# Gate prefix sums by scan instructions, a spread hand-over from the first FFN to the mixer, and the first half of w2 asked for in two parts

## The diff under test

The order of the loads in the first FFN is another one: w2's halves are asked for as two parts each (w and v), and a6, a7, a9 and a14 come at other places. At the hand-over the squares of a group no longer wait for all eight residuals, the norms of groups 0 and 1 are worked in halves among the residuals of the next group, the mixer's first eight fills take group 0 of four columns and then group 1, the first four fills have a PSUM bank each, and the column sums of group 2 stand behind the first fill. The gate sums over 768 and 256 tokens and the running maxima over 256 are done by scan instructions where there were ten, eight and sixteen shifted adds or maxima.

```diff
--- before.py
+++ after.py
@@ -456,7 +456,7 @@
 
 def mixer_order():
     F = lambda us: [("F",) + u for u in us]
-    o = [("F", "o", c, g) for c in range(8) for g in range(2)]
+    o = [("F", "o", c, g) for b in range(2) for g in range(2) for c in range(4 * b, 4 * b + 4)]
     out = o[:8] + [("GPX",), ("GPO",)] + o[8:] + F(of_head(0, "qkv")) + F(of_head(1, "qk")) + [("GTX",), ("GTO",)]
 
     out += weave([("D", u, 0, d) for u in range(2) for d in range(2)], F(of_head(0, "x")))
@@ -699,17 +699,17 @@
     G.dma_start(out=T.aw[b % 2][:].rearrange("p k n -> p (k n)"), in_=k.I["w_ada"][b]).then_inc(S.aw[b % 2], 16)
 
 
-def pool_w2_load(k, hf):
+def pool_w2_load(k, hf, quarters):
     G, T, S, I = k.nc.gpsimd, k.T, k.S, k.I
-    for q in range(4):
+    for q in quarters:
         if hf:
 
             G.wait_ge(S.o, 6 * (q + 1))
         G.dma_start(out=T.w2[:, q * 2816:(q + 1) * 2816], in_=I["f1w2"][hf, q]).then_inc(S.w2[q], 16)
 
 
-F1LOADS = ("g0", "a4", "g1", "a5", "w0", "g2", "a6", "a7", "a8", "g3", "a9", "a10", "a11", "g4", "w1", "a12", "a13",
-           "g5", "a14", "a15", "a16", "a17")
+F1LOADS = ("g0", "a4", "g1", "a5", "w0", "a6", "g2", "a7", "v0", "a8", "a9", "g3", "a10", "a11", "g4", "w1", "v1", "a12", "a13",
+           "a14", "g5", "a15", "a16", "a17")
 
 
 def pool_ffn1_loads(k):
@@ -724,7 +724,7 @@
         elif what[0] == "a":
             pool_ada_load(k, n)
         else:
-            pool_w2_load(k, n)
+            pool_w2_load(k, n, (0, 1) if what[0] == "w" else (2, 3))
 
 
 def pool_w2f_load(k, q):
@@ -1020,9 +1020,8 @@
                     if ADA_AT[b] == 21:
                         pe_ada_turn(k, b)
 
-            if hf == 1 and g > 0 and oc == 5:
+            if hf == 1 and g > 0 and oc == 2:
                 pe_norm(k, 3 + g - 1, 512)
-    pe_norm(k, 5, 512)
 
 
 def pe_ffn2(k):
@@ -1096,14 +1095,15 @@
 def pe_fill(k, u):
     T, S, E = k.T, k.S, k.nc.tensor
     n = FILLS.index(u)
-    ps = T.ps[n % 2]
-    if n >= 2:
-        e, c = FILL_AT[FILLS[n - 2]]
+    ps = fill_bank(T, n)
+    if n >= 4:
+        e, c = FILL_AT[FILLS[n - 4 if n < 6 else n - 2]]
         E.wait_ge(S.pa if e == "A" else S.pv, c)
     else:
 
-        E.wait_ge(S.res, 48)
-        E.wait_ge(S.hh, 4 + n)
+        E.wait_ge(S.res, (43, 44, 46, 47)[n])
+    if n in (0, 4):
+        E.wait_ge(S.hh, 4 + n // 4)
     slot, val = RING[("ml", block_of(u))]
     wv = kcview(T.ring[slot], 512)
     E.wait_ge(S.wr[slot], val)
@@ -1129,9 +1129,15 @@
     inst.then_inc(S.pj, 1)
 
 
+def fill_bank(T, n):
+
+    return T.ps[(0, 1, 3, 4)[n] if n < 4 else n % 2]
+
+
 def pe_gates_others(k):
 
     T, S, E = k.T, k.S, k.nc.tensor
+    E.wait_ge(S.res, 48)
     E.wait_ge(S.hh, 6)
     E.wait_ge(S.g_wg, 16)
     pst = T.pst[0][:].bitcast(F32)
@@ -1177,6 +1183,8 @@
     for t in ORDER:
         kind = t[0]
         if kind == "F":
+            if t[1:] == FILLS[1]:
+                pe_norm(k, 5, 512)
             pe_fill(k, t[1:])
         elif kind == "GPX":
             pe_gates_others(k)
@@ -1472,10 +1480,12 @@
 
 
 
-def act_norm_squares(k, j, g, own, res=None):
+def act_norm_squares(k, j, g, own, res=None, parts=range(4), x1=None):
 
     T, S, A = k.T, k.S, k.nc.scalar
-    for i in range(4):
+    for i in parts:
+        if x1 is not None:
+            A.wait_ge(S.res, x1 + 2 * (i + 1))
         sqv = T.sqb[i][:].rearrange("p (c n) -> p c n", c=2)
         if j:
             A.wait_ge(S.nss, 4 * (j - 1) + i + 1)
@@ -1776,8 +1786,7 @@
     act_norm_in(k, 1)
     act_ffn1(k)
     for g in range(3):
-        A.wait_ge(S.res, 24 + 8 * (g + 1))
-        act_norm_squares(k, 3 + g, g, False)
+        act_norm_squares(k, 3 + g, g, False, x1=24 + 8 * g)
         act_norm_root(k, 3 + g, 512)
     act_mixer(k)
 
@@ -1789,24 +1798,27 @@
 
 
 
-def dve_norm_scale(k, j, g, own):
+def dve_norm_scale(k, j, g, own, halves=(0, 1)):
 
     T, S, V = k.T, k.S, k.nc.vector
     V.wait_ge(S.nrt, j + 1)
+    a, b = 4 * halves[0], 4 * halves[-1] + 4
     for x, o, n in xpieces(T, g, own):
-        inst = V.tensor_tensor(T.hh[:, g, :, o:o + n], x[:], T.rstd[j % 2][:, o:o + n].unsqueeze(1).to_broadcast([128, KC, n]), ALU.mult)
-    inst.then_inc(S.nrx, 1)
-
-
-def dve_norm_mod(k, j, g, n, ni):
+        inst = V.tensor_tensor(T.hh[:, g, a:b, o:o + n], x[:, a:b, :], T.rstd[j % 2][:, o:o + n].unsqueeze(1).to_broadcast([128, b - a, n]), ALU.mult)
+    if halves[-1] == 1:
+        inst.then_inc(S.nrx, 1)
+
+
+def dve_norm_mod(k, j, g, n, ni, halves=(0, 1)):
 
     T, S, V = k.T, k.S, k.nc.vector
     V.wait_ge(S.nrx, j + 1)
     w = WHICH[g]
-    for kc in range(KC):
+    for kc in range(4 * halves[0], 4 * halves[-1] + 4):
         inst = V.tensor_scalar(T.hh[:, g, kc, 0:n], T.hh[:, g, kc, 0:n], T.modA[:, ni, kc, w:w + 1], T.modB[:, ni, kc, w:w + 1],
                                ALU.mult, ALU.add)
-    inst.then_inc(S.hh, 1)
+    if halves[-1] == 1:
+        inst.then_inc(S.hh, 1)
 
 
 def dve_norm_half(k, i):
@@ -1901,9 +1913,10 @@
             oc, g = (n // 3, n % 3) if hf == 0 else (n % 8, n // 8)
             dve_residual(k, out, out % 6, oc, g, False, 0)
             out += 1
-            if hf == 1 and g > 0 and oc == 7:
-                dve_norm_scale(k, 3 + g - 1, g - 1, False)
-                dve_norm_mod(k, 3 + g - 1, g - 1, 512, 1)
+            if hf == 1 and g > 0 and oc in (3, 4):
+                dve_norm_scale(k, 3 + g - 1, g - 1, False, (oc - 3,))
+            if hf == 1 and g > 0 and oc in (5, 6):
+                dve_norm_mod(k, 3 + g - 1, g - 1, 512, 1, (oc - 5,))
     dve_norm_scale(k, 5, 2, False)
     dve_norm_mod(k, 5, 2, 512, 1)
 
@@ -1925,12 +1938,9 @@
     X = [t[:, 512:1280] for t in T.FX]
     V.wait_ge(S.g_ex, 1)
     ch.inc(V.tensor_tensor(X[0], X[0], mu, ALU.mult))
-    src, sft, dst = 0, 1, 1
-    while sft < 768:
-        ch.wait()
-        ch.inc(V.tensor_tensor(X[dst], X[src], T.FX[src][:, 512 - sft:1280 - sft], ALU.add))
-        src, dst, sft = dst, 3 - dst, 2 * sft
-    P = T.FX[src]
+    ch.wait()
+    ch.inc(V.tensor_tensor_scan(X[1], T.onesf[0:64, 0:1].to_broadcast([64, 768]), X[0], 0.0, ALU.mult, ALU.add))
+    P = T.FX[1]
     ch.wait()
     ch.inc(V.tensor_copy(T.g1[:, 1:2], P[:, 1279:1280]))
     ch.wait()
@@ -1962,12 +1972,9 @@
 
     T, S, V, ch = k.T, k.S, k.nc.vector, k.vv
     V.wait_ge(S.g_lo, 1)
-    src, sft, dst = 0, 1, 1
-    while sft < 256:
-        ch.inc(V.tensor_tensor(T.FO[dst][:, 128:384], T.FO[src][:, 128:384], T.FO[src][:, 128 - sft:384 - sft], ALU.add))
-        ch.wait()
-        src, dst, sft = dst, 3 - dst, 2 * sft
-    P = T.FO[src]
+    ch.inc(V.tensor_tensor_scan(T.FO[1][:, 128:384], T.onesf[0:64, 0:1].to_broadcast([64, 256]), T.FO[0][:, 128:384], 0.0, ALU.mult, ALU.add))
+    ch.wait()
+    P = T.FO[1]
     ch.inc(V.tensor_copy(T.g1[:, 8:9], P[:, 383:384]))
     ch.wait()
     ch.inc(V.scalar_tensor_tensor(out=P[32:64, 128:384], in0=T.FO[0][32:64, 128:384], scalar=T.g1[32:64, 8:9], in1=P[32:64, 128:384],
@@ -1975,14 +1982,13 @@
     ch.wait()
     ch.inc(V.scalar_tensor_tensor(out=T.CO[0][:, 128:384], in0=T.ps[2][64:128, 0:256], scalar=T.gb[:, 0:1], in1=P[:, 128:384],
                                   op0=ALU.add, op1=ALU.add))
-    src, sft, dst = 0, 1, 1
-    while sft < 256:
-        ch.wait()
-        ch.inc(V.tensor_tensor(T.CO[dst][0:32, 128:384], T.CO[src][0:32, 128:384], T.CO[src][0:32, 128 - sft:384 - sft], ALU.max))
-        ch.inc(V.tensor_tensor(T.CO[dst][32:64, 128:384], T.CO[src][32:64, 128:384], T.CO[src][32:64, 128 + sft:384 + sft], ALU.max))
-        src, dst, sft = dst, 3 - dst, 2 * sft
     ch.wait()
-    U, R = T.CO[src][:, 128:384], T.CO[3 - src][:, 128:384]
+    fw, bw = T.CO[0][0:32, 128:384], T.CO[0][32:64, 383:127:-1]
+    ch.inc(V.tensor_tensor_scan(T.CO[1][0:32, 128:384], fw, fw, -3.0e38, ALU.max, ALU.max))
+    ch.inc(V.tensor_tensor_scan(T.CO[1][32:64, 383:127:-1], bw, bw, -3.0e38, ALU.max, ALU.max))
+    src = 1
+    ch.wait()
+    U, R = T.CO[src][:, 128:384], T.CO[2][:, 128:384]
     ch.inc(V.tensor_scalar(U, U, T.g1[:, 3:4], None, ALU.max))
     ch.wait()
 
```

## What the kernel has to compute

```python
def adaln(cvec, w, b):
    m = jax.nn.silu(cvec) @ w + b                  # w_ada: 1024 x 9216
    return m.reshape(cvec.shape[0], N_MOD, D_MODEL)

def swiglu(h, w1, w3, w2):
    return (jax.nn.silu(h @ w1) * (h @ w3)) @ w2   # 1024 -> 2816 -> 1024

def layer(x, mods, l, p, ctx):
    m = [mods[:, j][:, None, :] for j in range(N_MOD)]
    hh = rmsnorm(x, g[0]) * (1 + m[1]) + m[0]
    x = x + 0.5 * m[2] * swiglu(hh, p['ffn1_w1'][l], p['ffn1_w3'][l], p['ffn1_w2'][l])
    hh = rmsnorm(x, g[1]) * (1 + m[4]) + m[3]
    y, ctx_out = token_mixer(hh, p, l, ctx)
    x = x + m[5] * y
    hh = rmsnorm(x, g[2]) * (1 + m[7]) + m[6]
    x = x + 0.5 * m[8] * swiglu(hh, p['ffn2_w1'][l], p['ffn2_w3'][l], p['ffn2_w2'][l])

# in the mixer, for each chunk of each head and direction
b = jnp.cumsum(fc, axis=-1)                        # fc: log of the forget gate
log_d = jnp.where(tril, b[..., :, None] - b[..., None, :] + ic[..., None, :], -jnp.inf)
m_t = jnp.maximum(b + m[..., None], jnp.max(log_d, axis=-1))
```

## The kernel as it stood

| core 1, stretch (us) | what runs | TensorE busy (us) | granted clock | DMA share | GB/s |
|---|---|---|---|---|---|
| 110 to 115 | first FFN, half 0 | 5.00 | 1.00 | 1.03 | 162 |
| 120 to 125 | same | 5.00 | 1.00 | 1.01 | 172 |
| 125 to 130 | same | 0.26 | 0.93 | 0.81 | 151 |
| 130 to 135 | same | 4.07 | 0.50 | 0.14 | 25 |
| 145 to 150 | same | 5.00 | 1.00 | 0.02 | 3 |
| 180 to 185 | same | 4.02 | 0.66 | 1.05 | 172 |
| 437 to 447 | hand-over to the mixer | 6.50 | 0.83 | 0.18 | 53 |
| 466 to 500 | projections beside the gate sums | 33.18 | 1.00 | 0.25 | 36 |

### Its profile

The page is one execution under the profiler, slowest core; times in us unless marked ns, Lnnn a source line. Parts: engine busy times, 40 slices in busy tenths (PEclk is TensorE's granted clock), DMA queues, the critical chain, the costliest instruction groups (busy, mean ns, idle before and its releaser), DMA issues.

```text
span 1173.6 us, 19664 instructions; the slowest of 8 cores (1164.9 to 1173.6 us)
## 1 busy us (share of the span) xinstructions
PE 1057.5 (90%) x6830; PEld 589.6 (50%) x6830; DVE 460.9 (39%) x991; ACT 386.7 (33%) x832; POOL 89.1 (8%) x167
## 2 busy tenths in 40 slices
PE   1399899999999998989999689899879999999998
PEld 0144344444444444555666445555534458565655
DVE  0261112322112356824554456766653236322211
ACT  2242121001211135445345366766763123311100
POOL 3000000000000001010001021101101000000000
PEclk9999899999999999999999989999978999999999
DMA  9999668333744502233153271200077606988011
GB/s 171 234 157 168 110 92 148 61 52 70 132 72 83 99 18 37 41 78 90 37 109 82 74 110 45 64 11 28 10 131 122 116 1 109 163 153 165 6 55 54
DMA packets 31313, 104.43 MB, mean 89 GB/s; under 512 B 7988, under 2 KB 17332, under 8 KB 22900
## 3 DMA queue, kind: packets, MB, share of 16 engines
q0 software_dynamic: 16784, 81.60, 41.3%
q1 hardware_dynamic: 14436, 21.59, 5.6%
HBM read 173.22 MB, written 11.55 MB: 157 GB/s over the span
## 4 chain that ended last, share of the span: by engine, by line
PE 77%; DMA 8%; ACT 6%; DVE 4%; issue 4%; POOL 1%; another core or an unknown queue 0%; DVEq 0%; ACTq 0%; POOLq 0%
PE ps L929 13%; PE ps L1010 10%; PE ps L1049 9%; PE ps L1128 9%; PE ps L1430 7%; PE ps L1069 5%; DMA arena<-w_ada 4%; PE ps L1117 4%; DMA wring<-f1w 4%; PE ps L909 4%; PE ps L1112 4%; PE ps L1366 3%; ACT arena L1732 2%; PE ps L1340 2%; PE ps L1444 2%
## 5 line engine op out<-in xcount | busy, mean ns | idle before, releaser
L929 PE MATMUL ps<-hh,wring 128*128 128x512 bf16 x864 | 192.6, 383 | 0.0
L1861 DVE TENSOR_TENSOR arena<-arena,ps 128x512 bf16<-128x512 f32 (+1 forms) x110 | 69.5, 634 | 276.3 <-PE ps L929 173.9
L1522 ACT ACTIVATE arena<-ps 128x512 f32<-128x512 f32 (+1 forms) x110 | 60.9, 555 | 307.5 <-PE ps L929 197.6
L1128 PE MATMUL ps<-hh,wring 128*128 128x512 bf16 (+1 forms) x704 | 136.9, 343 | 5.3 <-ACT arena L1560 2.3
L929 PEld LDWEIGHTS ps<-hh,wring 128*128 128x128 bf16 x864 | 84.3, 99 | 106.6 <-issue 10.5
L1049 PE MATMUL ps<-hh,wring 128*128 128x512 bf16 (+1 forms) x704 | 114.9, 326 | 0.9 <-DVE arena L1861 0.9
L1010 PE MATMUL ps<-arena 128*128 128x512 bf16 x528 | 114.8, 379 | 0.0
L1128 PEld LDWEIGHTS ps<-hh,wring 128*128 128x128 bf16 x704 | 65.9, 98 | 62.2 <-issue 13.7
L1049 PEld LDWEIGHTS ps<-hh,wring 128*128 128x128 bf16 x704 | 68.8, 98 | 46.5 <-issue 1.4
L1010 PEld LDWEIGHTS ps<-arena 128*128 128x128 bf16 x528 | 51.6, 98 | 62.0 <-issue 0.4
L1117 PE MATMUL ps<-wring,hh 128*128 128x256 bf16 x576 | 69.9, 276 | 0.1
(11 more groups left out here) (244 smaller groups left out, 1270.6 us busy)
## 6 DMA issues: line engine op xcount, KB each, us to landing
arena<-w_ada POOLq DMA_DIRECT2D x18, 1024.0 KB, 18.4
wring<-w_ml POOLq DMA_DIRECT2D x14, 1024.0 KB, 8.8
wring<-f2w POOLq DMA_DIRECT2D x8, 1024.0 KB, 16.2
wring<-f1w POOLq DMA_DIRECT2D x6, 1024.0 KB, 15.5
arena<-w_mg POOLq DMA_DIRECT2D x6, 1024.0 KB, 25.6
arena<-f1w POOLq DMA_DIRECT2D x8, 704.0 KB, 49.1
arena<-f2w POOLq DMA_DIRECT2D x4, 1408.0 KB, 20.4
nC<-stage SPq DMA_DIRECT2D x16, 256.0 KB, 2.2
```

Source lines behind the costliest of these rows:

```text
L929: inst = E.matmul(ps[:, 0:n], wv[:, kc, j * 128:(j + 1) * 128], T.hh[:, g, kc, 0:n], start=(kc == 0), stop=(kc == KC - 1))
L1128: inst = E.matmul(ps[:, 0:w], wv[:, kc, c0:c0 + 128], hv(T, kc, t0, w), start=(kc == 0), stop=(kc == KC - 1))
L1861: V.tensor_tensor(dst, T.sil[idx % 2][:, 0:n], T.ps[2 * (idx % 3) + 1][:, 0:n], ALU.mult).then_inc(S.mul, 1)
```

## Expected

TensorE was taken to bound the kernel; 10.5 us (first FFN), 5 us (hand-over) and 0 (gates) made 15.5 us on core 1, of which 14.5 us were taken off 1171.9, giving 1157.4 us, between 1152.5 and 1163.5 us.

## Measured

Faster: a run takes 1.3% less time than it did.

The changed kernel takes 1156.89 us (median of 4; 1155.91 to 1157.56) against 1171.84 us before, a ratio of 0.9874 with a 95% interval of 0.9856 to 0.9891: 15 us faster. Medians in this document are over all executions of a kernel, while the ratios leave out the few in which the cores of a die ran at a lower granted clock and took some per cent longer. The profiled execution took 1156.38 us.

The account below looks back on a forecast made before the run.

Parts of the forecast that it names:

- TensorE is the bound, and only its idle and slow time counts: First FFN, hand-over and gates: TensorE bounds the kernel there, so only its idle and slow-clocked time counts; no size of its own.
- The first FFN, 10.5 us: First FFN, core 1: 7.4 us of waits for w_ada go, plus 2.1 and 1.0 us of slow-clocked products after them.
- The half of w2 moved behind the late block, 1.4 MB or about 8 us, more than the longest wait: First FFN loads: 1.4 MB of w2 moved behind the w_ada block frees about 8 us, more than the longest wait.
- The hand-over, 5 us: Between the FFN's last products and the gate products: some 5 of 5.7 us go, group 2's norm chain running under fills.
- The gates, worth 0: Gate sums: scans cut perhaps 20 us of VectorE's chain, but TensorE is busy beside it, so worth 0.
- the 2.6 us wait at the turn: Turn of the gates: TensorE's 2.6 us wait follows ScalarE's order of work and stays.
- 14.5 us off and not 15.5, as another core would be slowest then: Whole kernel: core 1 gains 15.5 us, but another core is slowest then, so 14.5 us come off 1171.9 us.

## Review

### Why the prediction was right

The prediction was 1157.4 us (1152.5 to 1163.5) and 0.95 for faster; 1156.89 us was measured.

**TensorE is the bound, and only its idle and slow time counts: held.** The scans took some 18 us out of VectorE's chain of gate sums, and alone they left the time where it was (1.0011, 0.9994 to 1.0027).

**The first FFN, 10.5 us: held, 11.4 us on core 1, and this is the main cause of the outcome.** The forecast was that 1 MB blocks of w_ada came late because they stood behind megabytes that were needed later, and that their waits would go, with the slow clock after them. With the load order alone changed the kernel took 1165.1 us against 1173.9 (0.9916), 8.8 of the 15 us, and the stage from the first row block to the first w2 product, 82.1 to 92.5 us before, was 81.0 to 81.3 us on every core. Core 1's 11.4 us are 7.4 us of waits, 2.1 and 0.9 us of 48 products each at the lower clock (12.53 and 11.41 us against 10.47), and twice 0.5 us for the row block right behind a wait (1.02 us against 0.53), which the sum had left out. In the time the load order gave 8.8 us (6 to 14 by the interval), less than the 10.5 us put down for it; core 1 had been read in an execution 3.6 us slower than the median.

**The half of w2 moved behind the late block, 1.4 MB or about 8 us, more than the longest wait: right for one wait, and not needed.** With w2 split and the old order the first wait was gone, and a second one of up to 2.5 us stayed for the block that stood behind w1 and w3 (1167.0 us against 1172.7, 0.9951). With the two blocks moved ahead and w2 asked for whole, both were gone (0.9925, the same as the whole load order's 0.9916).

**The hand-over, 5 us: a little low for the stage, and not settled for the time.** The forecast was that 5 of the 5.7 us go in which TensorE had no work between the FFN and the gate products. That stretch fell from 18.5 to 12.6 us, 5.9 us, because the first four fills need group 0 alone and run while ScalarE and VectorE norm group 2; TensorE now waits 0.4 us there. It went below the 12.8 us of work that were counted, as this count took the fills in pairs (with that order kept, the stretch took 12.8 to 13.0 us). Alone, the new hand-over gave 3.5 us (0.9968), though the stage is the same on all cores. A part came back later in the mixer: with the hand-over alone the fills behind the gates took 351 us on the two slowest cores, at a granted clock of 0.96 and 0.97, where the most was 349.5 before, and the work behind the last fill 1.0 us more in the mean. On top of the load order it gave 5.9 us (0.9866 against 0.9916), and 2.6 us (0.9894) with the fills in pairs; the intervals of these ratios overlap.

**The gates, worth 0: right as measured, but two small terms were missed.** The stage from the gate products to the turn fell by 1.2 us. About 0.5 us of it came with the new hand-over, 0.3 of that by the order of the fills, and 0.7 us with the scans, since next to the new hand-over TensorE otherwise waits up to 0.9 us for a fill's eviction that stands behind VectorE's adds. The forecast that the 2.6 us wait at the turn stays was right (with the scans alone it is 2.6 us on every core); ScalarE has five short instructions between the two turns, whatever VectorE does.

**14.5 us off and not 15.5, as another core would be slowest then: right in size, not in its reason, and that is luck.** In the profiled executions the cores did not part but drew together, from 8.7 us between the shortest and the longest span to 1.6 us (2.6 to 5.3 us in the three other executions), and core 1 was still a slowest one. The 1 us was taken off for a change of the slowest core; what stood between core 1's 18.3 us and the 15 us of the medians was that its execution before was 3.6 us slower than the median and the one after 0.5 us faster. By the medians the terms missed on both sides, within the noise of the runs: the load order gave 8.8 us of time against 10.5, and the rest of the change some 6 us against 5.

What stays open: the fills behind the gates take about 1 us more in the changed kernel (means of 348.8 and 349.9 us over the cores). They did so with the scans alone (350.3 us) and with everything but the scans (349.9 us), but hardly with the hand-over alone (349.0 us) and not with the load order alone (348.5 us). On the core that was slowest before, the 2.8 us more go with a lower granted clock over that stage (0.96 against 0.98) and 3.4 us more of busy TensorE. No run isolates why the clock is lower for longer there. That the hand-over gives more time once the waits are gone is not shown, since the intervals of the times overlap.

### What to carry to other kernels

When all weights go through one queue, put them in the order of their first use and not in blocks of a kind: here two 1 MB blocks moved ahead of 1.5 and 2 MB that were needed 23 and 69 us later gave the whole gain of the load order. Price a TensorE wait with the slow work behind it, and compare the profiled execution with the median before you price the slowest core: here it was 3.6 us slower. Look at every core and every later stage: the new hand-over gave 6 us of stage on each core and 3.5 us of time alone. At the border of two stages, start the next with what needs only the groups that are done.

### What the hardware showed that was not expected

The scan is dearer per element than one shifted add: 64x768 took 1.75 us and 64x256 0.68 us, 2.1 ns per element ((1.75 - 0.68) / 512), against 0.95 and 0.41 us, 1.05 ns, for an add. It wins since one scan replaces ten adds, which took 10.45 us before. The Trainium skill ("DVE: opcode table, instruction layouts, handler registers and perf-mode slots", section "6. Datapath and trigger behaviour") says that the built-in scan program runs at half throughput; the trace agrees, with a ratio of 2.0.

In the changed kernel the change of ScalarE's function at the gates cost 1.31 us in all on core 1, from the end of L1607 (442.96 us) to the next ACTIVATE (444.27 us):

```profile
442.54 0.42 ACT L1607 ACTIVATE arena<-arena 64x256 f32<-64x256 f32 x1
442.98 1.28 ACT L1570 ACT_TABLE_LOAD   x1
444.27 1.09 ACT L1570 ACTIVATE arena<-ps 128x512 bf16<-128x512 f32 x2
```

The Trainium skill ("ScalarE: Activation LUTs", section "What ACT_TABLE_LOAD costs") has 1.28 us for the load, which agrees, and 2.66 us with a drain for each switch; no such drain stands in these rows, and the measurement decides.
